# Eight-row head norms, a merged output product and an earlier write-back in a hybrid decoder layer

## The chip, the core and the metric

The kernel runs as one program on one core of a Trainium2 chip. The core has TensorE (PE, whose weight loads the profile lists apart as PEld), VectorE (DVE), ScalarE (ACT), GpSimd (POOL) and SyncE (SP), each with its own instruction stream, and they meet at semaphores. The metric is device time in microseconds; before the change it is 4454.24 us, the median of three runs.

## The reference

One decoder layer for 2048 tokens of width 1024, in float32:

```python
h = _rmsnorm(x, g_mix);  z = h @ w_in          # one projection for everything below
# RWKV-7 mixing, 8 heads of 64, per head and token (state is 64 x 64):
kk = kk / max(sqrt(sum(kk * kk)), 1e-12)        # norm over each head of 64
state = state * w_t + (state @ -kk_t) * (kk_t * a_t) + v_t * k_t
o = state @ r_t
o = (o - mean(o)) * rsqrt(var(o) + GN_EPS)      # again over each head of 64
# native sparse attention, 8 heads in 2 key/value groups, three branches:
o = gate_c * o_compressed + gate_s * o_selected + gate_w * o_window
x = x + (sig(gate_r) * y_rwkv @ U_r + sig(gate_n) * y_nsa @ U_n) @ w_out
x = x + HierMoE(RMSNorm(x));  x = x + sig(...) * RMSNorm(p @ W_pp);  y = RMSNorm(x)
```

## The kernel before

The program is a row of stages, with a barrier between them: the front stage (`stage_front`: the projection and the RWKV mixing), the attention stage (`stage_nsa`: a short preparation and then the query loop), and the mixing, expert and output stages, which the change leaves alone.

**Front stage.** The sequence is cut into 16 chunks of 128 tokens. The mixing of a chunk is a long chain of small products, and the projection is cut into short runs of `L523` products ("slots", 22 to a chunk) that are written between them by hand, so that PE has work while the chain waits for another engine. PE executes everything in that written order. A float32 product shows as two PE records (passes); `L523` are single-pass products.

Three small pieces are touched by the change.

- The sum of squares over each head (`norms`, `L566` for the keys and `L570` for the output of the chunk before). Heads lie in pairs on 128 partitions, four pairs. Each pair's 128x128 block is the moving operand and a 128x32 matrix `head2` the stationary one; pair `i` writes the 32 PSUM partitions of `quad(i)`. ACT takes the root (`L849`, `L851`), DVE clamps and inverts (`L1030`, `L1031`).
- The way back (`expand`, `L578` and `L581`): a 128x128 matrix `expand2` for each pair spreads the inverse norms over 64 partitions for each head.
- The output product of a chunk (`L736` to `L740`): for each pair, the state part as two 64-column halves, then two products of `U` and two of the values, all added up in one PSUM area.

The same sums stand once more behind the last chunk for the last two outputs (`L756`, `L760`).

**Attention stage.** The query loop works on 64 units, each a query tile `t` of 128 tokens, a group `g` and a branch (WIN or SEL), and on 412 blocks of 128 keys in all. One block is one step. In a step PE transposes the probabilities (`L1689`), ACT copies them (`L1775`), DVE makes the remainder (`L1885`), and two steps later PE multiplies them with the values (`L1714`). When a unit's last block has been multiplied, ACT copies the sum to `oT` (`L1787`).

The class `Plan` lays further work on the steps, by tables that PE, ACT and DVE share: score runs (PE `L1702`, DVE `L1877`, and the exponentials `L1762` on ACT), and events that all go through one PSUM bank, `misc`, one after the other: `scores` (`L1655`, read by DVE `L1797`), `turn` (`L1660`, read by ACT `L1742`), `out` (`L1664`, `L1667`), `back` (`L1672`, which turns `oT` back and which DVE adds to the result at `L1813` or `L1843`) and `turn_y` (`L1677`). An event waits until the event before it has been read. With f the first step of the next unit, `back` stands at step f + 3 and a tile's `turn_y` at f + 4 of its last unit. Within a step PE does the transposes, then the events, then the score runs, then the product with the values.

Of the kernel before, what the change touches and what calls it, by code (L numbers as in the profile page):

```python
# [11 lines left out]
ALU = mybir.AluOpType  # L12
ACT = mybir.ActivationFunctionType
# [3 lines left out]
P = 128  # L17
# [3 lines left out]
NT = S // P  # L21
NB = S // 512
HD = 64
# [129 lines left out]
CH = P  # L153
NCH = S // CH
PAIRS = RW_W // P
B16, B32, B64 = 16, 32, 64
# [61 lines left out]
def stage_front(nc, A, Z):  # L218
# [8 lines left out]
    with ExitStack() as ctx:  # L227
        st = Stage(nc, ctx, "fr")
# [20 lines left out]
        nv, rn = st.sb("nv", [P, 2, CH]), st.sb("rn", [P, 2, CH])  # L249
        head2, expand2 = st.sb("head2", [P, B32]), st.sb("expand2", [P, PAIRS, P])  # L250
        average, same_rk = st.sb("average", [P, P]), st.sb("same_rk", [P, PAIRS, P])
        eps = st.sb("eps", [P, 1])
        q_scale = st.sb("q_scale", [P, NSA_W // P])
# [11 lines left out]
        state, mid = st.sb("state", [P, PAIRS, HD]), st.sb("mid", [P, PAIRS, P])  # L265
# [4 lines left out]
        xb, eb, cb = st.ps("xb", [P, 2, 512]), st.ps("eb", [P, 2, 512]), st.ps("cb", [P, 2, 512])  # L270
# [11 lines left out]
        tw_ok, lw_ok, aa_ok, go_ok, nv_ok, sqo_ok, kkn_ok = (  # L282
            st.sem(n) for n in ("tw_ok", "lw_ok", "aa_ok", "go_ok", "nv_ok", "sqo_ok", "kkn_ok"))
# [19 lines left out]
        quad = lambda i: slice(i * B32, (i + 1) * B32)  # L303
# [138 lines left out]
        def _(pool):  # L442
            n = [0]

            def step(ins):
                ins.then_inc(pool_set, 1)
                n[0] += 1
                pool.wait_ge(pool_set, n[0])

            def keep_where(t, pattern, base, cm, op, fill=0.0):  # L450
                step(pool.affine_select(out=t, in_=t, compare_op=op, fill=fill, base=base, pattern=pattern, channel_multiplier=cm))
# [25 lines left out]
            step(pool.memset(head2[:, :], 0.0))  # L477
            for s in range(2):
                step(pool.memset(head2[s * HD:(s + 1) * HD, s:s + 1], 1.0))
            step(pool.memset(expand2[:, :, :], 0.0))  # L480
            keep_where(expand2[:, :, :].rearrange("p i (s d) -> p i s d", s=2), [[-B32, PAIRS], [-1, 2], [0, HD]], 0, 1, ALU.not_equal, 1.0)
            pool.sem_inc(pool_lead, 1)
            for c in range(NCH):
                pool.wait_ge(mc_ok, 2 * c + 2)
# [14 lines left out]
        def _(pe):  # L499
# [61 lines left out]
            def norms(c, post):  # L561
                pe.wait_ge(aa_ok, c + 1)
                if c < NCH:
                    pe.wait_ge(sq_ok, c + 1)
                    for i in range(PAIRS):
                        ins = pe.matmul(cb[quad(i), 1, 0:CH], head2[:, :], sq[:, i, :], start=True, stop=True)  # L566
                if post >= 0:
                    pe.wait_ge(sqo_ok, post + 1)
                    for i in range(PAIRS):
                        ins = pe.matmul(cb[quad(i), 1, CH:2 * CH], head2[:, :], tt[:, i, :], start=True, stop=True)  # L570
                ins.then_inc(nv_made, 1)

            def expand(c, post):
                pe.wait_ge(rn_ok, c + 1)
                if c < NCH:
                    pe.wait_ge(lw_ok, c + 1)
                    for i in range(PAIRS):
                        ins = pe.matmul(cb[:, 0, i * P:(i + 1) * P], expand2[:, i, :], rn[:, 0, :], start=True, stop=True)  # L578
                if post >= 0:
                    for i in range(PAIRS):  # L580
                        ins = pe.matmul(cb[:, 1, i * P:(i + 1) * P], expand2[:, i, :], rn[:, 1, :], start=True, stop=True)  # L581
                ins.then_inc(kn_made, 1)

            def bonus_sum(c):
# [37 lines left out]
            def chunk(c):  # L622
                k, nxt, post = c % 2, c + 1, c - 1
# [108 lines left out]
                slot()  # L732
                for i in range(PAIRS):
                    dst = [xb[s * HD:(s + 1) * HD, 0, i * CH:(i + 1) * CH] for s in range(2)]
                    for s in range(2):
                        pe.matmul(dst[s], mid[:, i, s * HD:(s + 1) * HD], ar[:, k, i, 1, :], start=True, stop=False)  # L736
                    for s in range(2):
                        pe.matmul(dst[s], U[:, 2 * i + s, :], M[:, 2 * i + s, 1, :], start=False, stop=False)
                    for s in range(2):
                        ins = pe.matmul(dst[s], tok[:, 2, 2 * i + s, :], M[:, 2 * i + s, 3, :], start=False, stop=True)  # L740
# [6 lines left out]
            for post in (NCH - 2, NCH - 1):  # L747
                if post == NCH - 1:
                    pe.wait_ge(u_ok, NCH)
                    mean(post)  # L750
                pe.wait_ge(sqo_ok, post + 1)
                pe.wait_ge(wt_ok, NCH)
                if post == NCH - 1:
                    pe.wait_ge(scaled, post)
                for i in range(PAIRS):
                    ins = pe.matmul(cb[quad(i), 1, CH:2 * CH], head2[:, :], tt[:, i, :], start=True, stop=True)  # L756
                ins.then_inc(nv_made, 1)
                pe.wait_ge(rn_ok, post + 3)
                for i in range(PAIRS):
                    ins = pe.matmul(cb[:, 1, i * P:(i + 1) * P], expand2[:, i, :], rn[:, 1, :], start=True, stop=True)  # L760
                ins.then_inc(kn_made, 1)

        @block.scalar
        def _(act):
# [78 lines left out]
            def norm_roots(c, post):  # L843
                act.wait_ge(nv_made, c + 1)
                act.wait_ge(pool_lead, 2)
                if c:
                    act.wait_ge(rn_ok, c)
                if c < NCH:
                    ins = act.activation(nv[:, 0, :], cb[:, 1, 0:CH], ACT.Sqrt)  # L849
                if post >= 0:  # L850
                    ins = act.activation(nv[:, 1, :], cb[:, 1, CH:2 * CH], ACT.Sqrt, bias=eps[:, 0:1], scale=1.0 / HD)  # L851
                ins.then_inc(nv_ok, 1)

            def exps(c):
# [90 lines left out]
            act.activation(nv[:, 1, :], cb[:, 1, CH:2 * CH], ACT.Sqrt, bias=eps[:, 0:1], scale=1.0 / HD).then_inc(nv_ok, 1)  # L945

        @block.vector
        def _(dve):
# [289 lines left out]
WIN, SEL = 0, 1  # L1238
# [3 lines left out]
class Plan:  # L1242
# [5 lines left out]
    def __init__(self):  # L1248
# [1766 lines left out]
```

## Time and profile before

| | |
|---|---|
| median of 3 runs | 4454.24 us (4449.84 to 4457.25) |
| the profiled execution's own time | 4457.25 us |
| its span, first to last instruction | 4455.5 us |
| PE busy | 3931.1 us, 88% |
| PEld busy | 3203.8 us, 72% |
| DVE busy | 2445.6 us, 55% |
| ACT busy | 1986.3 us, 45% |
| POOL busy | 555.2 us, 12% |
| mean granted TensorE clock | 0.935 of full speed |

The front stage takes about the first 1565 us and the query loop of the attention about 1684 to 2715 us. Busy means that at least one instruction of the engine is under way. PE records overlap, as a product starts before the one ahead has drained, so a record's duration is longer than what it costs in a stream; in a row of the timeline, "x8" is eight records in direct succession and the duration reaches from the first start to the last end. Granted clock 1.00 stands for 2.4 GHz and 0.50 for 1.2 GHz.

### The profile page before, as it was taken

The page shows a single profiled execution, that of the slowest core. Times are in us where ns is not written, and L with a number is a line of the kernel's source. Part 1 is how long each engine was busy: PE and PEld are TensorE (multiplying, and loading weights), DVE is VectorE, ACT ScalarE, POOL GpSimd, SP SyncE. Part 2 cuts the span into 40 slices and gives each one's busy share as a digit, 9 for nine tenths or more (in the row PEclk, how much of TensorE's full clock was granted, in tenths as well). Part 3 has the DMA queues.
Part 4 walks back from the last instruction along what each step waited for, and adds up shares of the span by engine and source line. Part 5 has one row for each costly group of instructions (what it writes and reads, how often), then busy time and mean ns, then how long its engine had stood idle before and what let it go on. Part 6 is the DMA issues. An engine that isn't in the chain of part 4 may idle for free. (4 is left out here: it accounts for less than half of the span.)

```text
span 4455.5 us, 69868 instructions
## 1 busy us (share of the span) xinstructions
PE 3931.1 (88%) x26848; PEld 3203.8 (72%) x26849; DVE 2445.6 (55%) x4139; ACT 1986.3 (45%) x3142; POOL 555.2 (12%) x842
## 2 busy tenths in 40 slices
PE   7899999999988848888888876999689999999698
PEld 5687877777766627676667765899578888887587
DVE  2455555554555416677676644444476555567465
ACT  2433333433333216566565643222166455566465
POOL 0111121111212001111111111100111000001110
PEclk9999999999998959999999976999789999999899
DMA  4443443433423150000000003433278666689542
GB/s 131 131 112 101 132 120 94 127 103 89 110 73 90 51 127 13 10 15 15 15 20 17 20 10 109 146 128 119 99 290 322 226 230 236 236 324 354 223 143 92
DMA packets 512952, 557.22 MB, mean 125 GB/s; under 512 B 106285, under 2 KB 374573, under 8 KB 511629
## 3 DMA queue, kind: packets, MB, share of 16 engines
q1 hardware_dynamic: 471476, 457.94, 32.1%
q0 software_dynamic: 16416, 59.78, 3.6%
q10 hardware_dynamic: 24784, 35.71, 2.5%
q8 instruction: 188, 3.08, 0.3%
q14 instruction: 88, 0.71, 0.0%
HBM read 439.78 MB, written 113.57 MB: 124 GB/s over the span
## 5 line engine op out<-in xcount | busy, mean ns | idle before, releaser
L523 PE MATMUL fr_fb<-fr_hT_h,fr_w_h 128*128 128x512 f32 (+1 forms) x1312 | 532.7, 406 | 7.7 <-DVE fr_hT_r L978 6.0
L523 PE MATMUL fr_fb<-fr_hT_h,fr_w_r 128*128 128x512 f32 (+1 forms) x1312 | 531.9, 405 | 0.0
L523 PE MATMUL fr_fb<-fr_hT_r,fr_w_h 128*128 128x512 f32 (+1 forms) x1312 | 531.7, 405 | 0.0
L958 DVE TENSOR_TENSOR fr_w_r<-fr_w_raw,fr_w_h 128x1024 fp32r<-128x1024 f32 (+1 forms) x164 | 198.1, 1209 | 491.4 <-ACT fr_w_h L774 490.3
L1885 DVE TENSOR_TENSOR aq_p_lo<-aq_t_bank,aq_p_hi 128x512 fp32r<-128x512 f32 x412 | 282.0, 690 | 260.1 <-ACT aq_p_hi L1775 257.2
L1775 ACT CAST aq_p_hi<-aq_t_bank 128x512 fp32r<-128x512 f32 x412 | 240.1, 585 | 356.3 <-PE aq_t_bank L1689 354.4
L798 ACT COPY fr_zs<-fr_fb 128x512 f32<-128x512 f32 (+1 forms) x148 | 87.1, 589 | 507.0 <-PE fr_fb L523 506.6
L523 PEld LDWEIGHTS fr_fb<-fr_hT_h,fr_w_h 128*128 128x128 f32 (+1 forms) x1312 | 248.5, 189 | 72.1 <-issue 10.4
L523 PEld LDWEIGHTS fr_fb<-fr_hT_h,fr_w_r 128*128 128x128 f32 (+1 forms) x1312 | 248.5, 189 | 63.6 <-issue 11.3
L134 PE MATMUL ex_gu<-wx_gate_w,ex_xT 128*128 128x512 f32 x1176 | 289.3, 402 | 4.7 <-DVE ex_xT L2641 4.7
L523 PEld LDWEIGHTS fr_fb<-fr_hT_r,fr_w_h 128*128 128x128 f32 (+1 forms) x1312 | 248.6, 190 | 62.1 <-issue 9.6
L134 PE MATMUL ex_yps<-ex_down_w,ex_hidT 128*128 128x512 f32 x1176 | 286.1, 399 | 2.6 <-DVE ex_hidT L2657 2.6
L134 PE MATMUL ex_gu<-ex_up_w,ex_xT 128*128 128x512 f32 x1176 | 282.4, 395 | 0.0
L1702 PE MATMUL aq_s_bank<-at_k_hi,aq_q_s 128*128 128x512 f32 (+3 forms) x544 | 217.5, 401 | 52.6 <-DVE aq_least L1877 46.1
L134 PEld LDWEIGHTS ex_gu<-wx_gate_w,ex_xT 128*128 128x128 f32 x1176 | 219.7, 190 | 55.4 <-issue 3.3
L134 PEld LDWEIGHTS ex_gu<-ex_up_w,ex_xT 128*128 128x128 f32 x1176 | 220.9, 188 | 53.5
L134 PEld LDWEIGHTS ex_yps<-ex_down_w,ex_hidT 128*128 128x128 f32 x1176 | 217.2, 188 | 51.5 <-DVE ex_hidT L2657 2.8
L1714 PE MATMUL aq_o_bank<-aq_p_hi,at_v 128*128 128x512 f32 x412 | 200.5, 487 | 24.4 <-ACT aq_oT L1787 24.1
L1689 PE MATMUL aq_t_bank<-at_ident,aq_sc_odd 128*128 128x128 f32 x1104 | 182.8, 292 | 33.9 <-ACT aq_sc_odd L1762 17.4
L1689 PEld LDWEIGHTS aq_t_bank<-at_ident,aq_sc_odd 128*128 128x128 f32 x1104 | 145.6, 150 | 90.7 <-DVE aq_p_lo L1885 30.8
L2636 DVE TENSOR_TENSOR wx_gate_w<-wx_raw,wx_gate_w 128x2048 fp32r<-128x2048 f32 x62 | 139.3, 2289 | 119.1 <-ACT wx_gate_w L2585 119.1
L1702 PE MATMUL aq_s_bank<-at_k_lo,aq_q_s 128*128 128x512 f32 (+3 forms) x544 | 189.8, 373 | 0.0
(474 smaller groups left out, 8778.2 us busy)
## 6 DMA issues: line engine op xcount, KB each, us to landing
wx_raw<-in_w_exp_gate_up SPq DMA_DIRECT2D x64, 2048.0 KB, 10.4
fr_w_raw<-in_w_in SPq DMA_DIRECT2D x160, 512.0 KB, 3.8
wx_raw<-in_w_exp_down SPq DMA_DIRECT2D x32, 2048.0 KB, 10.3
s_z<-fr_zs SPq DMA_DIRECT2D x160, 256.0 KB
s_rows<-ex_y ACTq DMA_DIRECT2D x50, 512.0 KB, 4.4
mx_mg<-s_z SPq DMA_DIRECT2D x32, 512.0 KB, 7.3
fr_zc<-s_z SPq DMA_DIRECT2D x15, 903.0 KB, 6.9
fr_x_t<-in_x SPq DMA_DIRECT2D x16, 512.0 KB, 5.2
```

The costliest lines, as they stand in the source:

```text
L134: one = lambda a, b, first, last: pe.matmul(dst, a.bitcast(F32R), b.bitcast(F32R), start=first, stop=last)
L523: ins = pe.matmul(bank[0:cols_, :], (w_h, w_h, w_r)[p][:, k, c, 0:cols_].bitcast(F32R), (hT_h, hT_r, hT_h)[p][:, c, :].bitcast(F32R), star ...
L798: act.copy(zs[0:width(j), m % ZS, :], fb[0:width(j), n % 2, :]).then_inc(tile_out, 1)
L958: dve.tensor_tensor(w_r[:, m % 2, :, 0:cols_].bitcast(F32R), w_raw[:, m % 2, :, 0:cols_], w_h[:, m % 2, :, 0:cols_], ALU.subtract).then_in ...
L1689: ins = pe.transpose(t_bank[:, n % 2, h * P:(h + 1) * P], sc_of(u)[:, h, at:at + P], ident[:, :])
L1702: ins = pe.matmul(dst, q_s[:, t % 2, g, h, :].bitcast(F32R), k[:, b, g, key + c:key + c + size].bitcast(F32R), start=n == 0, stop=n == 1)
L1714: ins = pe.matmul(o_bank[:, :], v2[:, b, kb, g, :].bitcast(F32R), flat(p[:, n % PT, :, :]).bitcast(F32R), start=first and p is p_hi, stop= ...
L1775: act.copy(flat(p_hi[:, n % PT, :, :]).bitcast(F32R), t_bank[:, n % 2, :]).then_inc(hi_ok, 1)
L1885: dve.tensor_tensor(flat(p_lo[:, n % PT, :, :]).bitcast(F32R), t_bank[:, n % 2, :], flat(p_hi[:, n % PT, :, :]), ALU.subtract).then_inc(lo ...
L2636: ins = dve.tensor_tensor(lo[:, half].bitcast(F32R), raw[:, p, half], hi[:, half], ALU.subtract)
```

## The change

Four edits. The first two reshape the norms: `head8` is a 128x8 matrix for each pair, and the four products of `norms` now add up in the same 8 PSUM partitions, one row for each head; the root, the clamp and the inverse run on 8 partitions, and `expand8` spreads from 8 rows. The third writes the state part of the output product as one 128-column product for each pair in place of two halves. The fourth, in `Plan`, puts each `back` and `turn_y` one step earlier.

```diff
-        head2, expand2 = st.sb("head2", [P, B32]), st.sb("expand2", [P, PAIRS, P])
+        head8, expand8 = st.sb("head8", [P, PAIRS, 2 * PAIRS]), st.sb("expand8", [2 * PAIRS, PAIRS, P])
...
                     for i in range(PAIRS):
-                        ins = pe.matmul(cb[quad(i), 1, 0:CH], head2[:, :], sq[:, i, :], start=True, stop=True)
+                        ins = pe.matmul(cb[0:8, 1, 0:CH], head8[:, i, :], sq[:, i, :], start=i == 0, stop=i == PAIRS - 1)
...
-                        ins = pe.matmul(cb[quad(i), 1, CH:2 * CH], head2[:, :], tt[:, i, :], start=True, stop=True)
+                        ins = pe.matmul(cb[0:8, 1, CH:2 * CH], head8[:, i, :], tt[:, i, :], start=i == 0, stop=i == PAIRS - 1)
...
-                        ins = pe.matmul(cb[:, 0, i * P:(i + 1) * P], expand2[:, i, :], rn[:, 0, :], start=True, stop=True)
+                        ins = pe.matmul(cb[:, 0, i * P:(i + 1) * P], expand8[:, i, :], rn[:, 0, :], start=True, stop=True)
...
-                    for s in range(2):
-                        pe.matmul(dst[s], mid[:, i, s * HD:(s + 1) * HD], ar[:, k, i, 1, :], start=True, stop=False)
+                    pe.matmul(xb[:, 0, i * CH:(i + 1) * CH], mid[:, i, :], ar[:, k, i, 1, :], start=True, stop=False)
...
-                    ins = act.activation(nv[:, 0, :], cb[:, 1, 0:CH], ACT.Sqrt)
+                    ins = act.activation(nv[:, 0, :], cb[0:8, 1, 0:CH], ACT.Sqrt)
...
-            marks.append((f[u + 1] + 3, 3, u, "back", t, 2 * g + b))
+            marks.append((f[u + 1] + 2, 3, u, "back", t, 2 * g + b))
...
-            marks.append((f[self.at[t, 1, SEL] + 1] + 4, 4, NT - t, "turn_y", t, 0))
+            marks.append((f[self.at[t, 1, SEL] + 1] + 3, 4, NT - t, "turn_y", t, 0))
...
-        self.tail = 8
+        self.tail = 6
```

POOL builds `head8` and `expand8` before the first chunk with seven more instructions than before. The second norms call, the last outputs' sums and the other roots change in the same way as the lines shown.

On PE, in the output block of a chunk (`fr_xb` is the PSUM area of the output, `fr_mid` the state, `fr_U` and `fr_tok` the other stationary operands), before:

```order
L523 MATMUL fr_fb<-fr_hT_h,fr_w_r 128x512
L736 MATMUL fr_xb<-fr_ar,fr_mid 64x128 x2
L738 MATMUL fr_xb<-fr_M,fr_U 64x128 x2
L740 MATMUL fr_xb<-fr_M,fr_tok 64x128 x2
L736 MATMUL fr_xb<-fr_ar,fr_mid 64x128 x2
```

and after:

```order
L525 MATMUL fr_fb<-fr_hT_h,fr_w_r 128x512
L737 MATMUL fr_xb<-fr_ar,fr_mid 128x128
L739 MATMUL fr_xb<-fr_M,fr_U 64x128 x2
L741 MATMUL fr_xb<-fr_M,fr_tok 64x128 x2
L737 MATMUL fr_xb<-fr_ar,fr_mid 128x128
```

The pattern repeats four times; products over the full array now alternate with products on column halves.

On PE in the attention, around the end of unit (12, 0, WIN) (`aq_misc` is the shared bank; `L1655` is `scores`, `L1672` is `back`), before:

```order
L1689 MATMUL aq_t_bank<-at_ident,aq_sc_odd 128x128 x4
L1655 MATMUL aq_misc<-at_kcmp,aq_qf 128x127 x4
L1714 MATMUL aq_o_bank<-aq_p_hi,at_v 128x512
L1714 MATMUL aq_o_bank<-aq_p_lo,at_v 128x512
L1689 MATMUL aq_t_bank<-at_ident,aq_sc_odd 128x128 x4
L1672 MATMUL aq_misc<-aq_pair,aq_oT 128x64 x4
```

and after:

```order
L1690 MATMUL aq_t_bank<-at_ident,aq_sc_odd 128x128 x4
L1656 MATMUL aq_misc<-at_kcmp,aq_qf 128x127 x4
L1673 MATMUL aq_misc<-aq_pair,aq_oT 128x64 x4
L1715 MATMUL aq_o_bank<-aq_p_hi,at_v 128x512
L1715 MATMUL aq_o_bank<-aq_p_lo,at_v 128x512
```

The product with the values and the next transposes, which stood between the two events, now stand behind both. Counted over the whole plan, `back` directly behind `scores` in one step goes from 4 to 8 cases, directly behind `turn` from 8 to 2, behind `out` stays at 4, and the number of `back` events that share their step with score runs goes from 21 to 41 of 64.

## Rows read from the trace of the kernel before

**Rows 1.** Busy time by stretch (engines in order PE, PEld, DVE, ACT, POOL; then PEclk, DMA).
```profile
400.00:1400.00 1000.00, 949.87 (x9531) 752.39 (x9530) 536.98 (x794) 371.35 (x651) 150.67 (x330) 0.96 0.38 104
1600.00:2600.00 1000.00, 820.63 (x4770) 666.96 (x4770) 649.90 (x1764) 564.43 (x1208) 152.83 (x112) 0.92 0.08 21
1814.00:1820.00 6.00, 5.77 (x21) 5.01 (x22) 1.68 (x8) 0.70 (x2) 0.00 (x0) 0.52 0.16 46
```

**Rows 2.** Waits of PE before 1530 us: line, releaser, total us, times, longest.
```profile
PE fr_cb L640 <- DVE fr_M L1146: 12.2, 9, 4.8
PE fr_cb L578 <- DVE fr_rn L1031: 8.7, 9, 3.2
```

**Rows 3.** Timeline of PE, norm sums of one chunk: start us, duration us, records.
```profile
311.45 0.43 PE L566 MATMUL fr_cb<-fr_sq,fr_head 128*32 128x128 f32 x8
311.69 0.40 PE L570 MATMUL fr_cb<-fr_tt,fr_head 128*32 128x128 f32 x8
312.02 0.69 PE L676 MATMUL fr_xb<-fr_C,fr_M 32*32 32x32 f32 x32
```

**Rows 4.** Timeline of PE, full-array work beside 64x64 tiles.
```profile
709.32 0.40 PE L523 MATMUL fr_fb<-fr_hT_h,fr_w_r 128*128 128x512 f32 x1
709.55 1.05 PE L578 MATMUL fr_cb<-fr_rn,fr_expand 128*128 128x128 f32 x8
710.44 1.06 PE L581 MATMUL fr_cb<-fr_rn,fr_expand 128*128 128x128 f32 x8
711.42 1.14 PE L692 MATMUL fr_xb<-fr_C,fr_M 64*64 64x64 f32 x16
...
715.44 1.14 PE L698 MATMUL fr_eb<-fr_invT,fr_X 64*64 64x64 f32 x16
716.52 0.49 PE L703 MATMUL fr_cb<-fr_mid,fr_ar 128*128 128x128 f32 x2
```

**Rows 5.** Timeline of PE, inside the 711.42 block alone.
```profile
711.59 0.80 PE L692 MATMUL fr_xb<-fr_C,fr_M 64*64 64x64 f32 x11
```

**Rows 6.** Timeline of PE, output block of one chunk and the fills around it.
```profile
737.95 0.39 PE L523 MATMUL fr_fb<-fr_hT_h,fr_w_h 128*128 128x512 f32 x1
738.27 0.44 PE L736 MATMUL fr_xb<-fr_ar,fr_mid 128*64 128x128 f32 x4
...
740.72 0.39 PE L740 MATMUL fr_xb<-fr_M,fr_tok 128*64 128x128 f32 x4
741.04 0.50 PE L523 MATMUL fr_fb<-fr_hT_r,fr_w_h 128*128 128x512 f32 x1
```

**Rows 7.** Timeline of all engines, attention, end of SEL unit (13, 0).
```profile
1930.42 0.59 ACT L1787 COPY aq_oT<-aq_o_bank 128x512 f32<-128x512 f32 x1 [1.47 <-PE aq_o_bank L1714]
...
1930.57 0.48 PE L1702 MATMUL aq_s_bank<-at_k_hi,aq_q_s 128*128 128x512 f32 x1
...
1932.13 1.22 DVE L1877 CUSTOM_DVE_ANT_0 aq_sc_odd<-aq_s_bank,aq_tg 128x1024 f32<-128x1024 f32 x1
...
1933.20 1.00 PE L1672 MATMUL aq_misc<-aq_pair,aq_oT 128*128 128x64 f32 x8
...
1937.35 0.66 PE L1689 MATMUL aq_t_bank<-at_ident,aq_sc_odd 128*128 128x128 f32 x4 [1.72 <-ACT aq_sc_odd L1762]
```

**Rows 8.** Timeline of DVE, scores and back together: unit (13, 0, WIN).
```profile
1811.13 0.69 DVE L1885 TENSOR_TENSOR aq_p_lo<-aq_t_bank,aq_p_hi 128x512 fp32r<-128x512 f32 x1 [1.09 <-ACT aq_p_hi L1775]
...
1822.74 1.29 DVE L1885 TENSOR_TENSOR aq_p_lo<-aq_t_bank,aq_p_hi 128x512 fp32r<-128x512 f32 x2 [2.13 <-ACT aq_p_hi L1775]
```

**Rows 9.** The same where they stand one step apart: unit (12, 0, WIN).
```profile
1903.67 0.69 DVE L1885 TENSOR_TENSOR aq_p_lo<-aq_t_bank,aq_p_hi 128x512 fp32r<-128x512 f32 x1 [1.09 <-ACT aq_p_hi L1775]
...
1910.01 0.69 DVE L1885 TENSOR_TENSOR aq_p_lo<-aq_t_bank,aq_p_hi 128x512 fp32r<-128x512 f32 x1 [0.60 <-ACT aq_p_hi L1775]
```

**Rows 10.** Timeline of PE, back directly after scores.
```profile
1814.23 1.94 PE L1672 MATMUL aq_misc<-aq_pair,aq_oT 128*128 128x64 f32 x8 [1.25 <-DVE aq_cst L1797]
```

**Rows 11.** Timeline of PE, back directly after turn.
```profile
2279.62 1.07 PE L1672 MATMUL aq_misc<-aq_pair,aq_oT 128*128 128x64 f32 x8 [0.81 <-ACT aq_pct L1742]
```

More of the change, by code:

```diff
@@ L248, in stage_front @@
         dec_t, dec = st.sb("dec_t", [P, 2, PAIRS]), st.sb("dec", [P, 2, 2, PAIRS])
-        nv, rn = st.sb("nv", [P, 2, CH]), st.sb("rn", [P, 2, CH])
-        head2, expand2 = st.sb("head2", [P, B32]), st.sb("expand2", [P, PAIRS, P])
+        nv, rn = st.sb("nv", [2 * PAIRS, 2, CH]), st.sb("rn", [2 * PAIRS, 2, CH])
+        head8, expand8 = st.sb("head8", [P, PAIRS, 2 * PAIRS]), st.sb("expand8", [2 * PAIRS, PAIRS, P])
         average, same_rk = st.sb("average", [P, P]), st.sb("same_rk", [P, PAIRS, P])
@@ L476, in _ @@
                 step(pool.tensor_copy(upper32[quad(i), :], upper[quad(i), 0, quad(i)]))
-            step(pool.memset(head2[:, :], 0.0))
-            for s in range(2):
-                step(pool.memset(head2[s * HD:(s + 1) * HD, s:s + 1], 1.0))
-            step(pool.memset(expand2[:, :, :], 0.0))
-            keep_where(expand2[:, :, :].rearrange("p i (s d) -> p i s d", s=2), [[-B32, PAIRS], [-1, 2], [0, HD]], 0, 1, ALU.not_equal, 1.0)
+            step(pool.memset(head8[:, :, :], 0.0))
+            for i in range(PAIRS):
+                for s in range(2):
+                    step(pool.memset(head8[s * HD:(s + 1) * HD, i, 2 * i + s:2 * i + s + 1], 1.0))
+            step(pool.memset(expand8[:, :, :], 1.0))
+            keep_where(expand8[:, :, :], [[2 * HD, PAIRS], [1, P]], 0, -HD, ALU.is_ge)
+            keep_where(expand8[:, :, :], [[-2 * HD, PAIRS], [-1, P]], HD, HD, ALU.is_gt)
             pool.sem_inc(pool_lead, 1)
@@ L577, in expand @@
                     for i in range(PAIRS):
-                        ins = pe.matmul(cb[:, 0, i * P:(i + 1) * P], expand2[:, i, :], rn[:, 0, :], start=True, stop=True)
+                        ins = pe.matmul(cb[:, 0, i * P:(i + 1) * P], expand8[:, i, :], rn[:, 0, :], start=True, stop=True)
                 if post >= 0:
                     for i in range(PAIRS):
-                        ins = pe.matmul(cb[:, 1, i * P:(i + 1) * P], expand2[:, i, :], rn[:, 1, :], start=True, stop=True)
+                        ins = pe.matmul(cb[:, 1, i * P:(i + 1) * P], expand8[:, i, :], rn[:, 1, :], start=True, stop=True)
                 ins.then_inc(kn_made, 1)
@@ L734, in chunk @@
                     dst = [xb[s * HD:(s + 1) * HD, 0, i * CH:(i + 1) * CH] for s in range(2)]
-                    for s in range(2):
-                        pe.matmul(dst[s], mid[:, i, s * HD:(s + 1) * HD], ar[:, k, i, 1, :], start=True, stop=False)
+                    pe.matmul(xb[:, 0, i * CH:(i + 1) * CH], mid[:, i, :], ar[:, k, i, 1, :], start=True, stop=False)
                     for s in range(2):
@@ L755, in _ @@
                 for i in range(PAIRS):
-                    ins = pe.matmul(cb[quad(i), 1, CH:2 * CH], head2[:, :], tt[:, i, :], start=True, stop=True)
+                    ins = pe.matmul(cb[0:8, 1, CH:2 * CH], head8[:, i, :], tt[:, i, :], start=i == 0, stop=i == PAIRS - 1)
                 ins.then_inc(nv_made, 1)
@@ L759, in _ @@
                 for i in range(PAIRS):
-                    ins = pe.matmul(cb[:, 1, i * P:(i + 1) * P], expand2[:, i, :], rn[:, 1, :], start=True, stop=True)
+                    ins = pe.matmul(cb[:, 1, i * P:(i + 1) * P], expand8[:, i, :], rn[:, 1, :], start=True, stop=True)
                 ins.then_inc(kn_made, 1)
@@ L848, in norm_roots @@
                 if c < NCH:
-                    ins = act.activation(nv[:, 0, :], cb[:, 1, 0:CH], ACT.Sqrt)
+                    ins = act.activation(nv[:, 0, :], cb[0:8, 1, 0:CH], ACT.Sqrt)
                 if post >= 0:
-                    ins = act.activation(nv[:, 1, :], cb[:, 1, CH:2 * CH], ACT.Sqrt, bias=eps[:, 0:1], scale=1.0 / HD)
+                    ins = act.activation(nv[:, 1, :], cb[0:8, 1, CH:2 * CH], ACT.Sqrt, bias=eps[0:8, 0:1], scale=1.0 / HD)
                 ins.then_inc(nv_ok, 1)
@@ L944, in _ @@
             act.wait_ge(rn_ok, NCH + 1)
-            act.activation(nv[:, 1, :], cb[:, 1, CH:2 * CH], ACT.Sqrt, bias=eps[:, 0:1], scale=1.0 / HD).then_inc(nv_ok, 1)
+            act.activation(nv[:, 1, :], cb[0:8, 1, CH:2 * CH], ACT.Sqrt, bias=eps[0:8, 0:1], scale=1.0 / HD).then_inc(nv_ok, 1)
         @block.vector
```

## The prediction

> **What bounds the kernel now.** The chain that ended last lies in the output stage, which the change leaves alone. So I read busy time by stretch first, for the two stages it touches. In the front stage PE is busy for 950 of 1000 us at a granted clock of 0.96, DVE for 537 and ACT for 371; in the attention PE has 821, DVE 650 and ACT 564 [rows 1]. The front stage is PE's written order, nearly without gaps: what PE takes longer there, the stage takes longer. The attention is a pipeline of three engines with some 180 us of gaps in 1000, where what counts is who waits for whom. Then the waits of PE in the front: the two that lie near the edits, DVE's masks and the inverse norms, come to 12.2 and 8.7 us in all over the stage [rows 2]. Last the timelines of PE around each edit. The reader is to see there at what distance passes follow each other, not how long one of them is.
>
> **Norm sums (heads).** Before, the four products of one sum write four different column strips, and their eight passes run side by side: from the keys' sum to the output's sum it is 311.69 - 311.45 = 0.24 us, and from there to the next group 312.02 - 311.69 = 0.33 [rows 3]. After, all four add up in the same eight partitions, so they must follow one another. Each still moves 128 float32 columns in two passes. A pass of that length in a plain stream takes (710.44 - 709.55) / 8 = 0.11 us [rows 4], and a narrower weight matrix doesn't shorten it, for the same 128 columns are moved. Eight passes: 0.88 us in place of 0.24, so +0.64 for each sum (for the second, 0.88 plus the 0.1 that the 0.33 holds for the change of tile size, less 0.33: +0.65). There are 16 sums for the keys and 14 for the outputs within the chunks: 30 x 0.645 = 19.4 us. Two more stand behind the last chunk, where nothing covers them; at 0.65 to 1.3 each (the upper end if the clock is halved there) I add 2 us. Together +21 us. Bounds: if the serial passes found some overlap after all they would still take more than the 0.24 of now, so 0 below; above, twice the pass, 45 us.
>
> **Output product.** The pair of 64-column halves runs side by side too, four passes in the time of two, so one 128-column product with two passes of 0.11 us costs what it replaces: 0.22 us. Nothing is won by halving the count. What changes is that full-array products now alternate with half-array ones. Rows 4 give the price of that. The full block L581 ends at 710.44 + 1.06 = 711.50. The 64x64 block behind it ends at 711.42 + 1.14 = 712.56; its passes are (0.80 - 0.22) / 10 = 0.058 us apart (0.22 is the length of one pass) [rows 5], so its first one ended at 712.56 - 15 x 0.058 = 711.69, 0.19 us behind the full block where 0.06 is the distance in the stream: full to tiles costs 0.13. The other way, L698 ends at 715.44 + 1.14 = 716.58 and L703's second pass at 716.52 + 0.49 = 717.01, its first 0.11 earlier at 716.90: 0.32 us behind, where 0.11 is usual, so tiles to full costs 0.21 [rows 4].
>
> The block now: from the end of the fill before it, 737.95 + 0.39 = 738.34, to the end of the fill behind it, 741.04 + 0.50 = 741.54, 3.20 us, of which the way out takes 741.54 - (740.72 + 0.39) = 0.43 [rows 6]. After: the first full product follows the fill without a switch, 2 x 0.11; four times a switch to halves and eight passes side by side in twos, 0.13 + 4 x 0.11 = 0.57; three times a switch back and two full passes, 0.21 + 2 x 0.11 = 0.43; and the same way out, 0.43. Sum 0.22 + 2.28 + 1.29 + 0.43 = 4.22 us, so +1.02 for each chunk, and 16 x 1.02 = 16.3 us. Bounds: nothing, if the two products to either side hide the switch; 20 us above.
>
> The Trainium skill (TensorEngine Tiling (Array Packing), Key Properties) says that changing the tiling mode drains TensorE. It is the reason it would give for the 0.21 and 0.13 us, and by it both halves of the alternation cost something, in the merged form too; the same page advises tiling wherever a dimension is 64 or less, which is what the edit gives up.
>
> **The way back (expand).** Eight rows in place of 128 leave the moved columns as they are: 0.11 us a pass [rows 4], no gain. If eight rows count as a tile of their own, each of the 16 calls pays the 0.13 us switch on the way in: +2 us; 0 if not. Root, clamp and inverse have as many elements on each partition as before; fewer partitions change nothing that I can see in any row, so 0. POOL's seven extra small instructions come at the very start, long before the first chunk needs them: 0.
>
> **What of this is hidden.** The additions stand in PE's order, and the engines that PE waits for are mostly started by products behind them, so they shift along. The waits of 12.2 and 8.7 us [rows 2] are the most that can shrink. I take 3 of these 21 us off. Front stage: 21 + 16.3 + 2 - 3 = +36 us, between 18 (no switch price) and 45.
>
> **Attention.** PE's work is the same; the places differ.
> - End of a SEL unit with heavy score runs (16 times). `back` moves from a light step into one with score runs. There `oT` is ready only at 1930.42 + 0.59 = 1931.01, while PE went on with score runs at 1930.57 [rows 7]. PE will now wait 0.4 us and do `back` (1.00 us) first, and DVE takes its part of `back` ahead of the mask that began at 1932.13. That mask feeds the exponentials for which PE waits at 1937.35 [rows 7]. ACT has other exponentials in hand meanwhile, so of the 1.4 us I expect 0.5 at the end: 16 x 0.5 = +8 (0 to 22).
> - `back` directly behind `scores`, 4 to 8. The shared bank must be read in between. The same three steps with the same work take 1822.74 - 1811.13 = 11.61 us with the two together [rows 8] and 1910.01 - 1903.67 = 6.34 with a step between [rows 9]: 5.3 us more. Part of that is the clock, which fell to 0.52 behind the wait of 1.25 us [rows 1, 10]. Such a wait alone would be 1 to 2 us. I take 2 for each of the four net cases: +8 (4 to 21).
> - `back` directly behind `turn`, 8 to 2. The wait that goes is 0.81 us each [rows 11]: 6 x 0.81 = -5 (-5 to -15, if the clock goes with some).
> - Ends of WIN units: the wait for `oT`, which PE has two products later today, comes before `back` instead: +3. The short units at the end, where a copy to `oT` waits for the `back` before it, are let go earlier: -2 (-12 to 0). `tail` only ends empty steps: 0.
>
> Attention: 8 + 8 - 5 + 3 - 2 = +12 us, between -15 and +35.
>
> **Sum.** 36 + 12 = +48 us on the profiled execution's own 4457.25 us (span 4455.5, and 1.75 around it) gives 4505. That execution is the longest of three, 3.0 above the median, so I say 4503 for a median.
>
> **Rivals.**
> - *The switches are free.* The order of full and half products is hidden by weight loads that run ahead, as PE does within a stream. For: the loads overlap there. Against: the 0.21 us between L698 and L703, where nothing else waits. Then 21 - 3 = 18 and the attention's 12: 4484.
> - *The attention gains.* The two events that no longer share a step save more than the new neighbours cost: -12 where I have +12. For: rows 8 and 9 show how dear one shared step can be. Against: there are four new pairs net behind `scores` for six fewer behind `turn`, and rows 11 price the latter low. 36 - 12: 4478.
> - *Faster than before.* One mechanism: every shared step undone is worth the 5.3 us of rows 8 and 9, and those made anew are worth the 1 us of rows 11. Undone are 8 + 4 pairs, new ones 2 + 8: -12 x 5.3 + 10 x 1 = -54 against the front's +36, so 4436. It decides from 3.8 us a pair undone on. Against: rows 11 stand for one of these pairs and show 0.81 us.
> - *The serial sums pay for their weight loads.* If each pass in the one strip also had to wait for its own load, a pass would be 0.22 us in place of 0.11 and a sum 1.76: 30 x 0.88 = 26 us more, 4529. The stream of L578 has the same rows and columns throughout and shows 0.11 [rows 4], which speaks against it. The Trainium skill (TensorE: Matmul & The Clock Gate, Part 3, The mechanism) says that a weight load overlaps matmuls in flight only where the row group differs; the sums' products all use every row, so by that rule this rival would be the forecast. The trace disagrees for L578.
>
> **How the numbers follow.** Forecast 0.61; free switches 0.16; attention gains 0.12; faster 0.05; loads 0.06. The time is the forecast's, 4503. The range reaches to the two lower cases' neighbourhood and up to the dear ends of the attention: 4470 to 4529. What a measurement of this kernel can tell from no change is about 0.2%, 9 us. Only the faster case (0.04) and the far end of the attention's gain lie below or near: faster 0.04, same 0.04, slower 0.92.
>
> **What would show it.** The keys' and outputs' sums must stand about 0.88 us from the next group, not 0.24; the output block between its two fills must be near 4.2 us, not 3.2; the front stage must end some 36 us later, and the attention's loop take some 12 us more, with longer steps where `back` stands behind `scores`. If the sums still fit in 0.3 us, or the output block stays at 3.2, that step is wrong. If the attention's loop is over 20 us shorter, its account is.

## The result and the profile after

The changed kernel takes 4531.41 us in the median of four runs (4522.34 to 4541.09); the kernel before took 4455.74 beside it (4449.84 to 4465.21). The ratio over all runs is 1.0158, 95% interval 1.0134 to 1.0182. It is slower, as forecast. Between the two medians of four it is 76 us where 48 were forecast, and the median lies 2 us above the upper end of the range. By the ratio, which rests on more runs, it is 70 us (60 to 81); on the 4454.24 us from which the forecast started that makes 4525, inside the range.

The stages by stretch, first of before, then of after: chunks of the front stage (from the first state of the RWKV mixing to the last), then the query loop (first to last remainder, `L1885`, now `L1886`). The columns are those of [rows 1].

```profile
238.20:1535.80 1297.60, 1226.79 (x12250) 970.05 (x12249) 679.77 (x1003) 461.06 (x805) 197.21 (x450) 0.96 0.37 102
1683.90:2711.70 1027.80, 853.12 (x4962) 705.48 (x4961) 676.33 (x1930) 588.96 (x1318) 144.77 (x92) 0.92 0.05 15
```

The same of after:

```profile
236.70:1588.10 1351.40, 1283.16 (x12130) 1005.11 (x12129) 678.47 (x1002) 460.74 (x805) 194.85 (x450) 0.95 0.36 98
1736.50:2777.50 1041.00, 863.92 (x4967) 706.46 (x4965) 676.45 (x1937) 589.55 (x1314) 144.75 (x92) 0.92 0.05 14
```

The chunks take 53.8 us more and the loop 13.2; the rest of the span is the same within 2 us. In the chunks PE is busy 56.4 us longer with fewer products, and its gaps shrink by 2.6. DVE and ACT do what they did. So the front stage lost its time inside PE's own order, and the granted clock, 0.96 before and 0.95 now, says that not all of it is passes: added up from the clock's own records, the chunks hold 99.0 us at 1.2 GHz before and 136.5 after.

The norm sums of the chunk of [rows 3], PE's timeline after:

```profile
311.09 1.04 PE L568 MATMUL fr_cb<-fr_sq,fr_head 128*8 128x128 f32 x8
311.96 1.04 PE L572 MATMUL fr_cb<-fr_tt,fr_head 128*8 128x128 f32 x8
312.93 0.69 PE L678 MATMUL fr_xb<-fr_C,fr_M 32*32 32x32 f32 x32
```

From start to start the sums stand 0.87 and 0.97 us apart, where [rows 3] had 0.24 and 0.33. The output block of the chunk of [rows 6], PE's timeline after:

```profile
756.50 0.40 PE L525 MATMUL fr_fb<-fr_hT_h,fr_w_h 128*128 128x512 f32 x1
756.73 0.38 PE L737 MATMUL fr_xb<-fr_ar,fr_mid 128*128 128x128 f32 x2
757.05 0.44 PE L739 MATMUL fr_xb<-fr_M,fr_U 128*64 128x128 f32 x4
757.32 0.39 PE L741 MATMUL fr_xb<-fr_M,fr_tok 128*64 128x128 f32 x4
757.63 0.49 PE L737 MATMUL fr_xb<-fr_ar,fr_mid 128*128 128x128 f32 x2
...
760.33 0.39 PE L741 MATMUL fr_xb<-fr_M,fr_tok 128*64 128x128 f32 x4
760.65 0.50 PE L525 MATMUL fr_fb<-fr_hT_r,fr_w_h 128*128 128x512 f32 x1
```

From the end of one fill to the end of the other it is (760.65 + 0.50) - (756.50 + 0.40) = 4.25 us, where it was 3.20. Over the whole stage the distances between ends of neighbouring passes add some 21 us at the sums and some 17 us at the output block; in the stretch of the chunks above, which holds 28 of the sums and 15 of the blocks, they add 18.7 and 15.8. Of the 56.4 us some 22 are left over, spread over products that nobody touched: `L523`, now `L525`, is busy 1613.5 us on the page for 1596.3, with the same 3 x 1312 products. The 37.5 us of additional half clock account for most of it: at 1.2 GHz a row of passes takes about twice its time (1.93 us for 1.00 at `back` below), so half of the 37.5, 19 us, is lost.

### The profile page after: what moved, and what is told of

Read it like the earlier page. It is cut to its first block and busy times, and to the rows that moved or that the text cites. A ratio compares the mean times of both kernels' runs of the same rounds, so it can differ in the third digit from the quotient of the medians.

```text
span 4522.4 us, 69615 instructions
## 1 busy us (share of the span) xinstructions
PE 3997.7 (88%) x26720; PEld 3236.5 (72%) x26721; DVE 2442.8 (54%) x4140; ACT 1986.3 (44%) x3138; POOL 547.3 (12%) x849
## 5 line engine op out<-in xcount | busy, mean ns | idle before, releaser
L525 PE MATMUL fr_fb<-fr_hT_h,fr_w_h 128*128 128x512 f32 (+1 forms) x1312 | 539.5, 411 | 7.8 <-DVE fr_hT_r L979 6.2
L525 PE MATMUL fr_fb<-fr_hT_r,fr_w_h 128*128 128x512 f32 (+1 forms) x1312 | 537.4, 410 | 0.0
L525 PE MATMUL fr_fb<-fr_hT_h,fr_w_r 128*128 128x512 f32 (+1 forms) x1312 | 536.6, 409 | 0.4 <-issue 0.4
L1886 DVE TENSOR_TENSOR aq_p_lo<-aq_t_bank,aq_p_hi 128x512 fp32r<-128x512 f32 x412 | 281.3, 690 | 268.8 <-ACT aq_p_hi L1776 267.5
L525 PEld LDWEIGHTS fr_fb<-fr_hT_h,fr_w_h 128*128 128x128 f32 (+1 forms) x1312 | 252.1, 192 | 74.0 <-issue 11.0
L525 PEld LDWEIGHTS fr_fb<-fr_hT_h,fr_w_r 128*128 128x128 f32 (+1 forms) x1312 | 251.9, 192 | 64.7 <-issue 11.0
L525 PEld LDWEIGHTS fr_fb<-fr_hT_r,fr_w_h 128*128 128x128 f32 (+1 forms) x1312 | 252.5, 192 | 63.2 <-issue 9.6
```

The source lines that it names most:

```text
L525: ins = pe.matmul(bank[0:cols_, :], (w_h, w_h, w_r)[p][:, k, c, 0:cols_].bitcast(F32R), (hT_h, hT_r, hT_h)[p][:, c, :].bitcast(F32R), star ...
L1886: dve.tensor_tensor(flat(p_lo[:, n % PT, :, :]).bitcast(F32R), t_bank[:, n % 2, :], flat(p_hi[:, n % PT, :, :]), ALU.subtract).then_inc(lo ...
```

## The experiments

Two questions: does each part cost what the forecast says, and what lowers the clock? Twelve kernels ran, each in several runs beside the kernel before. "Cost" below is ratio less one, times before's 4456 us. The last three columns are of one profiled execution each.

| kernel | median us | ratio, 95% interval | cost | chunks, us | half clock in the chunks, us | query loop, us |
|---|---|---|---|---|---|---|
| before | 4456 | | | 1297.6 | 99.0 | 1027.8 |
| after | 4531.41 | 1.0158 (1.0134 to 1.0182) | +70 | 1351.4 | 136.5 | 1041.0 |
| e1_heads | 4497.92 | 1.0089 (1.0076 to 1.0102) | +40 | 1332.7 | 133.1 | 1031.3 |
| e2_mid | 4472.45 | 1.0037 (1.0025 to 1.0048) | +16 | 1307.9 | 75.1 | 1031.1 |
| e3_mid_grouped | 4459.12 | 1.0012 (1.0003 to 1.0021) | +5 | 1299.0 | 88.7 | 1027.4 |
| e4_plan | 4475.72 | 1.0043 (1.0030 to 1.0056) | +19 | 1293.5 | 81.9 | 1045.2 |
| e5_head8 | 4469.82 | 1.0033 (1.0020 to 1.0046) | +15 | 1309.6 | 75.1 | 1024.2 |
| e6_head_wide | 4471.65 | 1.0034 (1.0021 to 1.0047) | +15 | 1303.9 | 64.8 | 1032.0 |
| e7_plan_clear | 4424.85 | 0.9923 (0.9910 to 0.9937) | -34 | 1290.1 | 75.1 | 999.0 |
| e8_plan_sel | 4455.61 | 1.0001 (0.9991 to 1.0012) | 0 | 1293.5 | 78.5 | 1026.0 |
| e9_spread32 | 4488.83 | 1.0077 (1.0061 to 1.0094) | +34 | 1321.2 | 109.2 | 1035.4 |
| e10_keys8 | 4484.96 | 1.0067 (1.0052 to 1.0082) | +30 | 1322.6 | 109.2 | 1028.2 |
| e11_after_spread128 | 4504.10 | 1.0108 (1.0092 to 1.0125) | +48 | 1321.4 | 61.4 | 1054.5 |
| e12_plan_quiet | 4422.18 | 0.9932 (0.9917 to 0.9948) | -30 | 1293.0 | 78.5 | 997.4 |

Before's median was 4456.40 beside e1 to e4, 4457.54 beside e5 to e8 and 4451.88 beside e9 to e12, so compare costs and not medians. The chunk code of before, e4, e7, e8 and e12 is the same, and its time scatters by 7.5 us (1290.1 to 1297.6) with the half-clock time; the loop of after, e4 and e11 is the same too, and scatters by 13.5. Differences between two profiles' stage totals that are smaller than this say nothing.

### The parts alone

**e1_heads.** The norm edits alone (sums in one strip and spread from eight rows), everything else as before.

> The head norms alone (head8 and expand8, root and inverse on 8 rows), output product and plan as before. Both theories: PE passes add 21 us for the serial sums and 2 us for the switch into the 8-row spread. Theory A (the front's further 18 us are lost clock, and it is the narrow serial products that lower it): +35 to +42 us, half-clock time in the chunks up by some 30 us from 99. Theory B (the clock is lowered by the alternation in the output product): +21 to +25 us and half-clock time near 99.

It cost 40 us (34 to 45), twice what the sums and their spread were to cost (21 + 2, less 3 absorbed). The number is theory A's, but its reason, the narrow sums, falls with e5 below.

**e2_mid.** The merged output product alone.

> The merged 128-column state product alone. Both theories: the output block takes 4.2 us in place of 3.2, 16 us in all. Theory A: +14 to +20 us, clock hardly changed. Theory B: +30 to +36 us, half-clock time in the chunks up by some 30 us.

+16 (11 to 21), the forecast's 16.3.

**e3_mid_grouped.** The same merged product, but all four stand ahead of the halves, so that the array changes its tiling once each way and not four times (with one `start` and one `stop` for the whole area):

```diff
+                for i in range(PAIRS):
+                    pe.matmul(xb[:, 0, i * CH:(i + 1) * CH], mid[:, i, :], ar[:, k, i, 1, :], start=i == 0, stop=False)
                 for i in range(PAIRS):
                     dst = [...]
-                    for s in range(2):
-                        pe.matmul(dst[s], mid[:, i, s * HD:(s + 1) * HD], ar[:, k, i, 1, :], start=True, stop=False)
...
```

> The same merged products, but all four stand ahead of the half-array ones, so the array changes between full and half tiles once in and once out in place of four times each. Switch theory: the block is back at 3.2 us and the kernel within 4 us of before. Rival (the full-array product is itself dearer than the two halves side by side): the block stays near 4.2 us and the kernel 14 to 20 us slower.

PE's timeline of e3, the same output block:

```profile
738.52 0.40 PE L523 MATMUL fr_fb<-fr_hT_h,fr_w_h 128*128 128x512 f32 x1
738.75 1.05 PE L734 MATMUL fr_xb<-fr_ar,fr_mid 128*128 128x128 f32 x8
739.74 0.44 PE L738 MATMUL fr_xb<-fr_M,fr_U 128*64 128x128 f32 x4
740.00 0.39 PE L740 MATMUL fr_xb<-fr_M,fr_tok 128*64 128x128 f32 x4
...
741.63 0.50 PE L523 MATMUL fr_fb<-fr_hT_r,fr_w_h 128*128 128x512 f32 x1
```

(741.63 + 0.50) - (738.52 + 0.40) = 3.21 us, as before the change. The same number of merged products, and +5 us (1 to 9) in place of +16: the price lies in the alternation. The Trainium skill (TensorEngine Tiling (Array Packing), Key Properties) says that a change of the tiling mode drains TensorE; the traces agree that it costs time, with ends 0.25 us apart from full to halves, 0.31 on the way back, and 0.11 within a form.

**e4_plan.** The earlier `back` and `turn_y` alone, with the shorter tail.

> The earlier back and turn_y alone. Theory (waits in the shared bank and for oT): the attention loop takes 13 us more as in the changed kernel, whole kernel +10 to +16. Rival (the attention's 13 us come from the changed phase behind the slower front, not from the plan): loop within 3 us of before, kernel within 4 us.

+19 (13 to 25), where the attention was put at 12. The costs of e1, e2 and e4 add up to 75, and after costs 70 (60 to 81): no help or hindrance between the parts shows within these intervals.

### What lowers the clock in the norms

The first suspect was the row of eight serial narrow passes of a sum; the other was the spread.

**e5_head8.** The sums in one strip as in the change, the spread from 128 rows, 120 of them with zero weights:

```diff
-        nv, rn = st.sb("nv", [2 * PAIRS, 2, CH]), st.sb("rn", [2 * PAIRS, 2, CH])
+        nv, rn = st.sb("nv", [2 * PAIRS, 2, CH]), st.sb("rn", [P, 2, CH])
+            step(pool.memset(rn[:, :, :], 1.0))
```

(against e1; `expand8` gets 128 rows as well.)

> The serial eight-column sums and the root and inverse on 8 rows, but the spread again from all 128 rows (rows 8 to 127 hold ones and meet zero weights). Theory A (the serial narrow sums carry the 21 us of passes and the lost clock): +36 to +41 us, 0 to 4 under the heads kernel's 41.5, half-clock time in the chunks 115 to 135 us. Rival (the eight-row spread is what lowers the clock): +18 to +24, half-clock time under 100 us.

+15 (9 to 20), and 75.1 us of half clock in the chunks. The sums in one strip don't lower the clock: they cost their passes and no more. What is left of e1's 40 us, some 25, goes with the rows of the spread, all that differs on PE.

**e6_head_wide.** e5 with `head8` padded to 128 columns, so that the sums use the full array.

> The same serial sums, but each stationary matrix is padded with zero columns to 128, so that the products use the full array; the number and length of the passes in a row stay, and the two changes of tile size around them change kind. If the clock falls because the sums are narrow: passes +21, clock as before, +18 to +27 us in all. If it falls because they take 0.6 us more and push the rest of the chunk apart, whatever their width: +34 to +42 us, as with eight columns.

+15 (9 to 21), as e5; the median lies below both expectations, which still had the sums as the cause. The width of the sums' weights makes no difference.

The place in the profile is the stretch right behind a spread. PE's timeline of after, one chunk:

```profile
912.52 1.15 PE L580 MATMUL fr_cb<-fr_rn,fr_expand 8*128 8x128 f32 x8 [1.26 <-DVE fr_rn L1032]
913.52 1.67 PE L583 MATMUL fr_cb<-fr_rn,fr_expand 8*128 8x128 f32 x8
915.12 1.97 PE L694 MATMUL fr_xb<-fr_C,fr_M 64*64 64x64 f32 x16
917.01 0.79 PE L525 MATMUL fr_fb<-fr_hT_r,fr_w_h 128*128 128x512 f32 x1
```

And of e5, the same chunk:

```profile
898.63 1.16 PE L581 MATMUL fr_cb<-fr_rn,fr_expand 128*128 128x128 f32 x8 [1.26 <-DVE fr_rn L1034]
899.63 1.06 PE L584 MATMUL fr_cb<-fr_rn,fr_expand 128*128 128x128 f32 x8
900.61 1.14 PE L695 MATMUL fr_xb<-fr_C,fr_M 64*64 64x64 f32 x16
901.68 0.50 PE L526 MATMUL fr_fb<-fr_hT_r,fr_w_h 128*128 128x512 f32 x1
```

The wait ahead of the spread is 1.26 us in both, and the first eight passes take as long. Then the products of after stretch: 1.67 for 1.06, 1.97 for 1.14, 0.79 for 0.50. The 12 us from the spread's start by stretch, e5:

```profile
898.60:910.60 12.00, 11.97 (x94) 10.53 (x95) 8.67 (x18) 4.11 (x8) 0.00 (x0) 1.00 0.24 71
```

After, and within it the stretch at the lower level:

```profile
912.50:924.50 12.00, 11.98 (x76) 10.33 (x77) 5.80 (x11) 3.52 (x7) 0.00 (x0) 0.72 0.08 28
913.80:920.60 6.80, 6.80 (x32) 5.68 (x32) 2.40 (x4) 0.58 (x1) 0.00 (x0) 0.50 0.00 0
```

PE is busy all of the time in both; the granted clock is 1.00 (2.4 GHz) in the one and 0.50 (1.2 GHz) for 6.8 us of the other. The busy share doesn't show the difference, only the clock column does.

**e9_spread32** and **e10_keys8.** The same as e5 with other doses: all spreads from 32 rows, or only the keys' spread from eight rows and the outputs' from 128.

The keys' line of e9 against e5 (in e10 it has 0:8; the outputs' two lines change in e9 alone):

```diff
-                        ins = pe.matmul(cb[:, 0, i * P:(i + 1) * P], expand8[:, i, :], rn[:, 0, :], start=True, stop=True)
+                        ins = pe.matmul(cb[:, 0, i * P:(i + 1) * P], expand8[0:32, i, :], rn[0:32, 0, :], start=True, stop=True)
```

> The sums in one strip as in the change, and the spread of the norms (L580, L583, L763) from 32 rows: the eight real ones and 24 rows whose weights are zero. The spread's passes keep their 128 moved columns. The run with the spread from 128 rows cost 12 to 14 us, the one with it from 8 rows 41. Theory R (what costs is that few rows of the array work in these passes, the fewer the worse, by the granted clock behind them): 32 rows lie between, 4475 to 4492, with some half-clock stretches right behind a spread. Theory T (a stationary of fewer than 128 rows is a change of tile, and that change costs, whatever the count of rows): as with 8 rows, 4498. Rival (only the eight-row form does it, with 32 rows nothing is seen): 4470, and no half-clock stretch behind a spread.

> The sums in one strip; the keys' spread (L580) from 8 rows, the outputs' spread (L583, L763) from 128. If each eight-row product adds its share, half of the 26 us between the two earlier runs: 4483. If what counts is the whole group of eight such products in a row, the four keys' products alone are too few to let the clock fall: 4470 as with 128 rows. If the keys' products alone suffice: 4497.

PE's timeline of e9 at a spread shows the form, with passes no further apart than with 128 rows:

```profile
322.83 0.39 PE L526 MATMUL fr_fb<-fr_hT_h,fr_w_r 128*128 128x512 f32 x1
323.14 1.15 PE L581 MATMUL fr_cb<-fr_rn,fr_expand 32*128 32x128 f32 x8
324.14 1.05 PE L584 MATMUL fr_cb<-fr_rn,fr_expand 32*128 32x128 f32 x8
```

Only the way in differs. The fill ends at 322.83 + 0.39 = 323.22, and the spread's first pass ends 0.30 us behind it (324.29 less seven distances of 0.11). It is 0.30 in e1 too, with eight rows, and 0.11 with 128 rows, in e5 as in [rows 4]. So both few-row forms bring a change of tile with them.

**e11_after_spread128.** The whole change with the spread from 128 rows.

> The whole change, but with the spread of the norms from 128 rows (24 times 5 rows more are ones with zero weights). If the parts add up, 26 us less than the changed kernel: 4505, and the half-clock time in the chunks comes down from 136 us to some 80. If the eight-row spread were harmless beside the other parts, 4531.

For each kernel I added up the half-clock time within 12 us of the start of each of the 16 spreads up to the last chunk's:

| spread | kernel | half clock behind the spreads, us | cost |
|---|---|---|---|
| 128 rows | e5, e6, e11 | 19, 11, 3 | +15, +15, (+48 with all parts) |
| 128 rows, old sums | before, e2, e3, e4, e7, e8, e12 | 16, 10, 10, 13, 11, 13, 12 | |
| keys from 8, outputs from 128 | e10 | 40 | +30 |
| 32 rows | e9 | 43 | +34 |
| 8 rows | e1, after | 58, 71 | +40, (+70 with all parts) |

The order is the same in both columns. e10 is where half of the eight-row products is expected to stand (4483 forecast, 4484.96 measured beside a lower before: +30, a little over half of the way from 15 to 40). e9 speaks against "only the eight-row form" and leaves the two other theories, few rows and a change of tile, close together: its 34 lies between e5's 15 and e1's 40, but the intervals of e9 (27 to 42) and e1 (34 to 45) overlap, so whether 32 rows are cheaper than eight isn't settled. e11 costs 22 us less than after, with the half-clock time in the chunks down from 136.5 to 61.4. A change of tile as such is not enough: e2 makes six more in each chunk than before, between full products and column halves, and has 75.1 us of half clock in its chunks, no more than before. Whether it is the number of rows that works, or the tile of 32 rows that both forms fall into, stays open; no run has a spread from more than 32 and fewer than 128 rows. Why such a spread lowers the clock no run here shows; that it does, with the same passes at the same distances and PE as busy, e1, e9 and e10 against e5 and after against e11 all show.

### The earlier way back

The waits of PE in the query loop (line, releaser, us in all, times, longest), before:

```profile
PE aq_o_bank L1714 <- ACT aq_oT L1787: 22.5, 21, 3.2
PE aq_t_bank L1689 <- DVE aq_p_lo L1885: 19.0, 30, 1.9
PE aq_t_bank L1689 <- ACT aq_sc_odd L1762: 17.4, 11, 2.6
...
PE aq_misc L1672 <- ACT aq_pct L1742: 11.1, 10, 2.5
```

After:

```profile
PE aq_misc L1673 <- ACT aq_oT L1788: 34.3, 41, 3.1
PE aq_t_bank L1690 <- ACT aq_sc_odd L1763: 27.5, 21, 2.6
PE aq_t_bank L1690 <- DVE aq_p_lo L1886: 24.7, 38, 2.0
...
PE aq_misc L1673 <- ACT aq_pct L1743: 3.8, 2, 2.0
```

The wait for `oT` is met at `back` now and has grown from 22.5 us in 21 places to 34.3 in 41; exponentials and remainders come late in more places (36.4 to 52.2 us); the wait behind `turn` is nearly gone. The place that I had priced at next to nothing is the end of a WIN unit whose step holds one score run. Unit (9, 1, WIN), PE and ACT, before:

```profile
2167.98 0.48 PE L1702 MATMUL aq_s_bank<-at_k_hi,aq_q_s 128*128 128x512 f32 x1
...
2168.92 0.57 ACT L1787 COPY aq_oT<-aq_o_bank 128x512 f32<-128x512 f32 x1
...
2169.63 0.47 PE L1714 MATMUL aq_o_bank<-aq_p_hi,at_v 128*128 128x512 f32 x1 [0.75 <-ACT aq_oT L1787]
...
2170.17 0.60 PE L1689 MATMUL aq_t_bank<-at_ident,aq_sc_odd 128*128 128x128 f32 x4
2170.60 1.00 PE L1672 MATMUL aq_misc<-aq_pair,aq_oT 128*128 128x64 f32 x8
```

After:

```profile
2230.62 0.57 ACT L1788 COPY aq_oT<-aq_o_bank 128x512 f32<-128x512 f32 x1
...
2231.24 1.93 PE L1673 MATMUL aq_misc<-aq_pair,aq_oT 128*128 128x64 f32 x8 [2.18 <-ACT aq_oT L1788]
...
2232.92 0.77 PE L1703 MATMUL aq_s_bank<-at_k_hi,aq_q_s 128*128 128x512 f32 x1
...
2235.20 1.06 PE L1690 MATMUL aq_t_bank<-at_ident,aq_sc_odd 128*128 128x128 f32 x4
```

Before, PE did the score run while ACT was still at the exponential ahead of the copy (the run is over at 2168.87, the copy starts at 2168.92), and waited 0.75 us. Now `back` stands ahead of the score run in the step, PE waits 2.18 us with nothing to do, and the score run comes behind it. Then the clock is down: the same forms take 0.77 for 0.48 and 1.06 for 0.60. By stretch, before and after:

```profile
2169.00:2175.00 6.00, 5.37 (x37) 4.75 (x38) 4.40 (x12) 3.86 (x9) 1.03 (x1) 1.00 0.00 0
```

```profile
2231.00:2237.00 6.00, 5.76 (x21) 4.97 (x22) 2.35 (x8) 1.37 (x4) 1.03 (x1) 0.53 0.00 0
```

The 11 ends of this kind cost 15.8 us together (after against before, step by step; this one, the dearest, 4.1). They repeat in e4's profile, with some 17 us. The half-clock time within these units grows from 12.5 to 29.7 us, so about half of the cost is clock.

**e8_plan_sel.** Only the SEL units' `back` one step earlier, and `turn_y` with it.

> Only the backs of SEL units (and turn_y) go one step earlier, those of WIN units stay. Compared unit by unit, in the plan kernel the loop grew by 10.1 us at the ends of WIN units and 9.1 at the ends of SEL units, and by -5.7 in the last 11 units. Theory (the cost belongs to the WIN units whose back now precedes a score run while oT is late): +2 to +9 us. The prediction's split (heavy SEL ends +8, WIN ends +3): +10 to +18.

No change (-4 to +5 us). So e4's 19 us lie with the WIN units' `back`, or in having both moved at once; no run moves the WIN units alone. The heavy SEL ends, which I had put at +8, come out near 0 in after too.

**e7_plan_clear.** Before, with `back` at f + 3 unless `scores`, `turn` or `out` stands there, else at f + 4 or f + 2; f + 2 for the last eleven units; `turn_y` one step behind the tile's last `back`:

```diff
-            marks.append((f[u + 1] + 3, 3, u, "back", t, 2 * g + b))
+            back.append(next((s for s in (own + 3, own + 4, own + 2) if s not in taken and s <= room), own + 3))
+            marks.append((back[u], 3, u, "back", t, 2 * g + b))
```

> The kernel before with another rule for back: step f+3 unless scores, turn or out stand there, then f+4 or f+2, and f+2 for the last 11 units; turn_y one step behind the last back. Steps with back behind another event fall from 16 to 2, backs among score runs from 21 to 14. Theory (a shared step costs a wait in the shared bank, and an early back among score runs exposes the wait for oT): -15 to -30 us. Rival (moving events only moves the waits): within 5 us of before.

It beats both kernels: 4424.85 us, -34 (-28 to -40), a little more than the 30 expected at most. Of the loop's 28.8 us less, 24 come from seven units: four whose `back` left the step of `scores` (13.8 us) and three whose `back` left that of `out` (10.4), 3.5 us each. Two that left `turn` for the step behind gained 0.4 each.

**e12_plan_quiet.** The same idea with another choice: among f + 3, f + 4 and f + 5 the step without such an event, then the one with the least score runs.

> The kernel before with another rule for the way back: of the third, fourth and fifth step behind the unit's last block, the one without scores, turn or out, and among these the one with the least width of score runs; the last eleven units at the second step. Six of the 64 ways back share a step with another event and six stand among score runs (2 and 14 in the earlier trial that ran in 4425 us). If score runs in the step are what costs most, 0 to 10 us less than that trial: 4415 to 4425. If sharing a step with another event is dearer, 5 us more: 4430. If a later way back costs by itself (the copy to oT's other half comes free later), 4440.

4422.18 us beside a before of 4451.88: -30, which can't be told from e7's -34. So it brought nothing that shows to have 6 instead of 14 of the `back` events among score runs. The same seven units gain 24 us here, and a `back` pushed two steps later loses nothing. The query loop of e12 by stretch:

```profile
1676.00:2675.00 999.00, 843.48 (x4970) 699.14 (x4968) 678.74 (x1937) 589.73 (x1320) 144.79 (x92) 0.93 0.05 15
```

Same work as before's loop, 10 us less of PE's time at a clock of 0.93 for 0.92, and 19 us less of gaps.

## Why the forecast was right in its sign and short in its size

- **Norm sums, +21.** Their passes cost some 21 us in the trace. Put alone on the chip (e5) they cost 15 (9 to 20), near the 18 that 21 less the 3 absorbed makes. The rival in which every pass waits for its load (1.76 us for a sum) fell at 0.87. The Trainium skill's rule (TensorE: Matmul & The Clock Gate, Part 3, The mechanism), that a load overlaps matmuls only where the row group differs, is not what this trace shows: all eight passes use every row and follow at 0.11 us. The same section also lets a load into the background weight buffer run ahead, which would fit.
- **Output product, +16.3.** Measured some 17 in the trace and +16 alone; the block is 4.25 us for the 4.22 forecast. The rival of free switches fell with e2 and e3.
- **The way back, +2.** This is the step that failed. "Eight rows in place of 128 leave the moved columns as they are" is true of the passes, and I stopped there. The switch on the way in, for which I had 2 us, is real: 0.30 us for 0.11, at most 3 us over 16 calls. What I put at nothing was the clock: with few rows in the spread, the products behind it run at 1.2 GHz more often. e1 against e5 prices rows and switch together at 25 us, after against e11 at 22; that is most of what the sum was short by, 28 us between the medians or 22 by the ratio. No bound in the forecast held it: I read distances between passes from rows taken at full clock, and asked the clock nothing.
- **Absorbed, -3.** PE's gaps in the chunks shrank by 2.6 us. DVE's mask came 1.6 us less late [rows 2], the inverse norms 1.8 later.
- **Attention, +12.** Alone it cost 19 (13 to 25); the profiled loop of after took 13.2 more, that of e4 17.4, that of e11 26.7. The sign and the order hold, but the parts don't, and that their sum came near is luck: heavy SEL ends about 0 for +8; the WIN ends with one score run +15.8 for +3, since I saw the wait move but not that it loses the score run as its cover, nor the clock behind it; `back` parted from `scores` in four places (units 6, 8, 25 and 27, counted from 0) -11, newly joined in four (10, 12, 29 and 31) +11, and in four more behind `scores` instead of `out` +1, in all about +1 for +8; `back` and `turn` parted about 0 for -5; the last ten units -5.7 for -2.
- **The rival that was to be faster** supposed that every shared step undone is worth 5.3 us [rows 8, 9], deciding from 3.8. e7 and e12 show 3.5 for `scores` and `out`, and 0.4 for `turn`. As a mechanism it was real for `scores` and `out`; but the change frees only four `back` events from such a step and puts eight others into one.
- **The range.** Its upper end, 4529, was the rival of the loads, which fell. The median came out 2 us above it, and 4525 by the ratio lies 4 us below. That it came so near is luck, for no bound in it had the clock behind the spread.

## What to carry to other kernels

Fewer products, or smaller ones, are not less time: a merge that makes full and half tiles alternate costs a switch each time, and costs 5 us in place of 16 when the merged products stand together. Price an edit on TensorE by the clock column behind it too, also where PE shows busy throughout; a reshaped operand may cost more in the products behind it than in its own. When a wait is moved, look at which work stood ahead of it as cover. And don't put two events that share one bank into the same step: with that rule alone e7 and e12 are 0.7 to 0.8% faster than the kernel before.

## What the runs showed of the hardware

- A short row of products with a stationary matrix of 8 or 32 rows is followed by stretches at 1.2 GHz far more often than the same row with 128 rows: 40 to 71 us of half clock behind 16 spreads against 3 to 19. The passes themselves are no slower (1.15 and 1.05 us for eight in e9, 1.16 and 1.06 in e5), and filling the other rows with zero weights is enough to avoid it. For this kernel that is worth 22 to 25 us.
- Serial products with only eight columns of weights do nothing of the kind (e5 against e6: no difference).
- From a full-array product to 64-column ones the ends stand 0.25 us apart, on the way back 0.31, against 0.11 in a stream. From a full-array product to one with 8 or 32 rows of weights it is 0.30.
- The chunks of before, e4, e7, e8 and e12 are the same code, and one execution of each shows 75 to 99 us of half clock there and a stage that differs by up to 7.5 us.
